# Seven projection tiles of a transformer layer, computed in pieces between the steps of its attention

### What does this kernel compute?

```python
def _even_mixer(h, hc, w_in, q_gain, k_gain, rpb, w_out, need_ctx):
    ...
    def project(t):
        qa, ka, va, qb, kb, vb = jnp.split(t @ w_in, EVEN_SPLITS, axis=-1)
        return (_rms_norm(_heads(qa, A_HEADS_2, HEAD_DIM), q_gain),
                _rms_norm(_heads(ka, A_KV_HEADS, HEAD_DIM), k_gain),
                _heads(va, A_KV_HEADS, HEAD_DIM),
                _heads(qb, B_HEADS_2, HEAD_DIM), _heads(kb, B_HEADS_2, HEAD_DIM), _heads(vb, B_HEADS_2, HEAD_DIM))
    ...
    ya = _dense_attention(qa.reshape(b, A_KV_HEADS, A_GROUP, length, HEAD_DIM), ka, va, kac, vac,
                          HEAD_SCALE).reshape(b, A_HEADS_2, length, HEAD_DIM)
    yb = _neighbourhood_attention(qb, kb, vb, kbc, vbc, rpb, HEAD_SCALE)
    y = _merge_heads(jnp.concatenate([ya, yb], axis=1)) @ w_out
    ...
```

### Which lines change?

Seven of the 18 tiles (the neighbourhood's queries and keys but for one) leave the input projection and become tiles of their own, each cut into four pieces. The 28 pieces are computed in steps 0 to 32 of the attention, between a step's first two transposes and the next step's scores, into the bank `STAT`; so the scores keep two banks instead of three. In steps 0 to 2 a piece stands in for matmuls that only kept the clock up. Since the projection's input lies in `HH` and `HL` until the pieces are done, the attention's outputs are kept whole in `BIG` and split into high and low parts in the last steps and after them, and the output projection takes its first two tiles chunk by chunk. The places of the probabilities, of one bias buffer and of the weight slabs move; the scaling of `X` on ScalarE moves from behind the attention into the projection; the normalisation of queries and keys and the turning of the values change places in it.

```diff
-                    order = [5, 14, 15, 16, 17, 4, 0, 1, 2, 3, 10, 11, 12, 13, 6, 7, 8, 9]
+                    order = [5, 4, 0, 1, 2, 3, 14, 15, 16, 17, 10]
...
+                    L["late_chunks"] = [6, 11, 7, 12, 8, 13, 9]
+                    L["late"] = [add("late", d["l0_w_in_2"], DC, [m * P], [TOK]) for m in L["late_chunks"]]
...
-            for x in [L["w_in"], L["ffn"][0][0]] + ([L["w_out"]] if blk == 0 else []):
+            for x in [L["w_in"], L["ffn"][0][0]] + ([L["w_out"]] if blk == 0 or l == 0 else []):
                 x.lead = 2
...
-        QK_CHUNKS, QK_AT, VALUES_AT = (4, 0, 1, 2, 3), 6, {2: (0, 1), 3: (2,), 4: (3,), 5: (4,)}
+        QK_CHUNKS, QK_AT, VALUES_AT = (4, 0, 1, 2, 3), 2, {7: (0, 1), 8: (2,), 9: (3,), 10: (4,)}
+
+        PIECES = 4
+
+        MIX_AT = {33: 0, 34: 1, 35: 2, 36: 3, 37: 4, 38: 5, 40: 6}
...
+                slots = ["T0", "T1", "G0", "G1", "T2", "G2"]
...
-                                  slots=[0, 1] + ([5 + p, 9 + p] if p else ["H7", "L7"]) + ["T0", "T1", "T2", 5],
+                                  slots=slots,
...
+                self.ring = 3 if self.diff else 2
...
+                self.pieces = {}
+                if "late" in L:
+                    pieces = [(x, c, i) for x, c in zip(L["late"], L["late_chunks"]) for i in range(PIECES)]
+                    self.pieces = {33 * i // len(pieces): piece for i, piece in enumerate(pieces)}
...
-                        rr.insert(2 if self.mla else len(rr), ("o", True, not self.diff, dict(step=c)))
+                        rr.insert(2 if self.mla else len(rr), ("o", True, self.mla, dict(step=c)))
...
+            def piece(x, i):
+
+                t, slot = x.t0, x.t0 % 2
+                if i == 0:
+                    pe.wait_ge(S.hi_ready, t + 1)
+                    pe.wait_ge(S.tile_free, t)
+                if i == 2:
+                    pe.wait_ge(S.lo_ready, t + 1)
+                for a, n, hi, ks in (((0, LAT, True, range(0, 5)),), ((0, LAT, True, range(5, 8)), (LAT, CTX, True, range(0, 4))),
+                                     ((LAT, CTX, True, range(4, 8)), (LAT, CTX, False, range(8))), ((0, LAT, False, range(8)),))[i]:
+                    for k in ks:
+                        if hi:
+                            mm(STAT[:, a:a + n], chunk_of(SPH, slot, DC, k), HH[:, k, a:a + n], k == 0, False)
+                            mm(STAT[:, a:a + n], chunk_of(SPH, slot, DC, k), HL[:, k, a:a + n], False, False)
+                        else:
+                            last = mm(STAT[:, a:a + n], chunk_of(SPL, slot, DC, k), HH[:, k, a:a + n], False, k == DC - 1)
+                if i == PIECES - 1:
+                    last.then_inc(S.tile_done, 1)
...
                     for e in range(2):
-                        if part == 0 and A.side(n, e) >= ring:
-                            pe.wait_ge(S.exp_done, A.side(n, e) - ring + 1)
+                        if part == 0 and A.side(n, e) >= A.ring:
+                            pe.wait_ge(S.exp_done, A.side(n, e) - A.ring + 1)
...
+                    if n in A.pieces:
+                        x, c, i = A.pieces[n]
+                        piece(x, i)
...
-                    if n < 3:
+                    if n < 3 and n not in A.pieces:
                         keep_clock(((13, 0, 0) if A.mla else (9, 7, 7) if A.diff else (8, 8, 0))[n], STAT if A.mla else AUX)
...
+                    turns_read()
                     pe.wait_ge(S.qk_ready, w.seen(S.qk_ready))
                     pe.wait_ge(S.swap_landed, 32)
                     attention(L["attention"], L)
...
+            def mix_natural(c):
+
+                parts = by_columns(HH[:, c, :], c + 2) if c >= 4 else [(slice(0, TOK), HH[:, c, :])]
+                for cols, dst in parts:
+                    last = act.activation(dst, shaped(big(c + 2 if c >= 4 else c)[:, cols], dst), ACT.Copy)
+                last.then_inc(S.mix_hi, w.one(S.mix_hi))
...
+                    if i == PIECES - 1:
+                        act.wait_ge(S.tile_done, x.t0 + 1)
+                        for cols, src in by_columns(STAT[:, 0:TOK], c):
+                            dst = big(c)[:, cols]
+                            last = act.activation(shaped(dst, src), src, ACT.Copy, scale=0.125 if c >= 10 else 1.0)
+                        last.then_inc(S.tile_free, 1)
...
+                    if A.pieces and n in MIX_AT:
+                        mix_natural(MIX_AT[n])
```

More of the change, by code:

```diff
@@ L128, in build @@
                 if l == 0:
-                    order = [5, 14, 15, 16, 17, 4, 0, 1, 2, 3, 10, 11, 12, 13, 6, 7, 8, 9]
+                    order = [5, 4, 0, 1, 2, 3, 14, 15, 16, 17, 10]
                     L["order"] = order
-                    L["w_in"] = add("w_in", d["l0_w_in_2"], DC, [m * P for m in order], [TOK] * 18)
+                    L["w_in"] = add("w_in", d["l0_w_in_2"], DC, [m * P for m in order], [TOK] * len(order))
+                    L["late_chunks"] = [6, 11, 7, 12, 8, 13, 9]
+                    L["late"] = [add("late", d["l0_w_in_2"], DC, [m * P], [TOK]) for m in L["late_chunks"]]
                 else:
@@ L191, in build, with chunks_of, chunk_of @@
         CKL = place("CKL", [P, 2, TOK], F32R, big0 + 12 * LAT * 4 + 2 * TOK * 4)
+        raw0 = at[0]
         RAW = [place(f"RAW{i}", [P, KMAX, P]) for i in range(2)]
+        sph0 = at[0]
         SPH = [place(f"SPH{i}", [P, KMAX, P], F32R) for i in range(2)]
+        spl0 = at[0]
         SPL = [place(f"SPL{i}", [P, KMAX, P], F32R) for i in range(2)]
+        GAPS = [place(f"GAP{i}", [P, TOK], F32, o + 4 * DC * P) for i, o in enumerate((raw0, sph0, spl0))]
+        assert 2 * (KMAX - DC) * P == TOK and sph0 - raw0 == 8 * KMAX * P
+        def chunks_of(buffers, slot, kc):
+            k0 = KMAX - kc if slot else 0
+            return buffers[slot][:, k0:k0 + kc, :]
+        def chunk_of(buffers, slot, kc, k):
+            return buffers[slot][:, (KMAX - kc if slot else 0) + k, :]
         pt0 = at[0]
@@ L237, in build @@
         assert 8 * CONVW <= 6272 and 6272 + 512 * 11 <= 4 * TOK * 4
-        BIAS = [[place(f"BIAS{r}{i}", [P, 4 * NEAR], F32, at0 + i * 16 * NEAR) for i in range(2)]
-                for r, at0 in enumerate((e0, big0 + 2 * TOK * 4))]
+        BIAS = [[place(f"BIAS{r}{i}", [P, 4 * NEAR], F32, o) for i, o in enumerate(places)]
+                for r, places in enumerate(((e0, e0 + 16 * NEAR), (big0 + 4 * TOK * 4, pt0 + 4 * LAT * 4)))]
         PTR = place("PTR", [P, 2 * NTC, LAT], F32, pt0)
@@ L598, in near_values @@
             return u + k if u < 3 else 3 * k
-        QK_CHUNKS, QK_AT, VALUES_AT = (4, 0, 1, 2, 3), 6, {2: (0, 1), 3: (2,), 4: (3,), 5: (4,)}
+        QK_CHUNKS, QK_AT, VALUES_AT = (4, 0, 1, 2, 3), 2, {7: (0, 1), 8: (2,), 9: (3,), 10: (4,)}
+        PIECES = 4
+        MIX_AT = {33: 0, 34: 1, 35: 2, 36: 3, 37: 4, 38: 5, 40: 6}
         SLOTS = {f"T{i}": TMP[i] for i in range(3)}
         SLOTS.update({f"E{i}": EXR[i] for i in range(3)})
-        SLOTS.update({f"H{c}": HHF[:, c, :] for c in range(4, 8)}, L7=HLF[:, 7, :])
+        SLOTS.update({f"G{i}": GAPS[i][:, :] for i in range(3)})
         SLOTS.update({c: big(c) for c in range(22)})
@@ L623, in attention_groups @@
             elif l == 0:
-                slots = ["T0", "T1", 5, "H4", "H5", "H6"]
+                slots = ["T0", "T1", "G0", "G1", 5, "G2"]
                 for p in range(4):
@@ L631, in attention_groups @@
                         add_group("plain" if seq[0] else "near", seq if seq[0] else (0, LAT, 0, 4), pair=p,
-                                  slots=[0, 1] + ([5 + p, 9 + p] if p else ["H7", "L7"]) + ["T0", "T1", "T2", 5],
+                                  slots=slots,
                                   maps=[(big(6 + p), big(10 + p), halves[e]) for e in range(2)],
-                                  v=[lambda j, c=64 * (2 * p + e): VTB[:, j, c:c + 64] for e in range(2)], rows=halves, dst=4 + p)
+                                  v=[lambda j, c=64 * (2 * p + e): VTB[:, j, c:c + 64] for e in range(2)], rows=halves, dst=6 + p)
             else:
@@ L753, in out_parts @@
             def out_parts(self, n, x, c):
-                G, blocks = self.steps[n]
-                if G["kind"] == "near":
-                    return [(slice(P * (u % 2), P * (u % 2) + P), grid_block(x[:, c, 0:LAT], u)) for u in (blocks[-1] - 1, blocks[-1])]
                 return [(slice(0, 256), x[:, c, self.out_cols(n)])]
@@ L764, in out_cols, with bank @@
                 return slice(at, at + 256)
+            def bank(self, n, e):
+                return PS[(2 * n + e) % self.ring]
             def scores(self, n, e, b=0):
@@ L769, in scores @@
                 nk = G["nj"] * P
-                ps = PS[e] if self.mla else PS[(2 * n + e) % 3]
+                ps = self.bank(n, e)
                 if self.mla:
@@ L847, in load @@
                 for c, m in pieces:
-                    sp.dma_start(RAW[slot][:, 0:x.kc, at:at + m], rows[:, :, c:c + m]).then_inc(S.slab_landed[slot], 16)
```

(96 more changed lines are left out.)

2 lines of the change are left out of this document (removed).

### What does the profiler show before the change?

How to read it: one execution, slowest core, us unless ns; L and a number is a source line. 1 busy time by engine, 2 the same in 40 slices (tenths; PEclk the granted TensorE clock), 3 DMA queues, 4 the chain that set the end, 5 groups by cost and what they waited for, 6 DMA issues and landing times.

```text
span 3561.4 us, 47397 instructions
## 1 busy us (share of the span) xinstructions
PE 3385.8 (95%) x18907; PEld 2755.0 (77%) x18907; DVE 2033.4 (57%) x3206; ACT 1310.7 (37%) x1974; POOL 426.7 (12%) x387
## 2 busy tenths in 40 slices
PE   7998999999999889999999889999999999999998
PEld 5776788888877667887887567888888866578886
DVE  3766456535557655868534756663555555564355
ACT  4346332212224454323233544321222545444233
POOL 2004450000000040000002541000000023200000
PEclk9999999999999999999999999999999999999999
DMA  5440133333322103546321112342432211123332
GB/s 188 139 136 13 43 59 120 131 99 126 125 62 72 48 2 107 189 160 202 105 58 42 25 37 61 110 138 90 130 128 68 57 36 32 32 77 99 96 100 73
DMA packets 477242, 321.87 MB, mean 90 GB/s; under 512 B 54872, under 2 KB 450558, under 8 KB 477024
## 3 DMA queue, kind: packets, MB, share of 16 engines
q1 hardware_dynamic: 467104, 304.13, 28.0%
q0 software_dynamic: 9920, 14.71, 1.6%
HBM read 313.20 MB, written 3.57 MB: 89 GB/s over the span
## 4 chain that ended last, share of the span: by engine, by line
PE 83%; DVE 8%; ACT 4%; issue 3%; DMA 1%; POOL 0%; SPq 0%; DVEq 0%; ACTq 0%; POOLq 0%
PE PS L1077 79%; PE PS L1389 3%; DVE CPROD L2707 2%; DVE TMP L2470 1%; DVE HL L2454 1%; DVE TMP L3008 1%; ACT BIG L1906 1%; DVE ATT L2541 1%; DMA RAW<-in_w_in 1%; ACT TMP L1832 1%; ACT SPH L1697 0%; DMA XSTG<-in_x 0%; ACT HH L1835 0%; ACT PTR L1884 0%; DVE CACC L2786 0%
## 5 line engine op out<-in xcount | busy, mean ns | idle before, releaser
L1077 PE MATMUL PS<-HH,SPH 128*128 128x512 f32 (+1 forms) x3424 | 1171.6, 355 | 32.5 <-ACT HH L1835 11.9
L1077 PE MATMUL PS<-HL,SPH 128*128 128x512 f32 (+1 forms) x3424 | 1132.8, 354 | 7.7 <-DVE HL L2454 7.4
L1077 PEld LDWEIGHTS PS<-HH,SPH 128*128 128x128 f32 x3424 | 650.0, 190 | 146.5 <-issue 34.2
L1077 PE MATMUL PS<-HH,SPL 128*128 128x512 f32 (+1 forms) x3424 | 737.0, 355 | 0.0
L1077 PEld LDWEIGHTS PS<-HL,SPH 128*128 128x128 f32 x3424 | 641.7, 190 | 101.6 <-DVE HL L2454 15.5
L2302 DVE TENSOR_TENSOR SPL<-RAW,SPH 128x1024 fp32r<-128x1024 f32 (+3 forms) x367 | 458.2, 1249 | 370.1 <-ACT SPH L1697 369.9
L1077 PEld LDWEIGHTS PS<-HH,SPL 128*128 128x128 f32 x3424 | 578.0, 190 | 97.8 <-issue 7.2
L1697 ACT ACTIVATE SPH<-RAW 128x1024 fp32r<-128x1024 f32 (+3 forms) x367 | 393.2, 1071 | 574.8 <-PE PS L1077 499.9
L1077 PE MATMUL PS<-MH,SPH 128*128 128x512 f32 (+1 forms) x1056 | 361.4, 355 | 0.8 <-ACT SPH L1697 0.8
L1077 PE MATMUL PS<-ML,SPH 128*128 128x512 f32 (+1 forms) x1056 | 358.6, 354 | 0.0
L2642 DVE SCALAR_TENSOR_TENSOR X<-PS,MOD,X 128x512 f32<-128x512 f32 (+1 forms) x144 | 95.3, 661 | 370.9 <-PE PS L1077 369.1
(11 more groups left out here) (339 smaller groups left out, 3555.3 us busy)
## 6 DMA issues: line engine op xcount, KB each, us to landing
MS<-in_mod_turned SPq DMA_DIRECT2D x144, 512.0 KB, 5.3
RAW<-in_l_w_up SPq DMA_DIRECT2D x88, 512.0 KB, 3.9
RAW<-in_w_gate SPq DMA_DIRECT2D x44, 512.0 KB, 4.2
RAW<-in_w_val SPq DMA_DIRECT2D x44, 512.0 KB, 4.2
RAW<-in_w_down SPq DMA_DIRECT2D x32, 704.0 KB, 4.8
RAW<-in_l_w_down SPq DMA_DIRECT2D x32, 704.0 KB, 4.7
RAW<-in_w_in SPq DMA_DIRECT2D x40, 512.0 KB, 4.4
MS<-in_w_mod SPq DMA_DIRECT2D x32, 512.0 KB, 4.7
```

The source lines that it names most:

```text
L1077: return pe.matmul(o, a, b, start=start, stop=stop)
```

### How fast was the old version?

| | before |
|---|---|
| time of the profiled execution | 3563.23 us |
| its span | 3561.4 us |
| TensorE matmul busy | 3385.8 us (95%) |
| VectorE busy | 2033.4 us (57%) |
| ScalarE busy | 1310.7 us (37%) |
| GpSimd busy | 426.7 us (12%) |
| mean granted clock of TensorE | 0.992 |

### What happened to the run time?

The edit hardly moved the run time (+0.31%).

The changed kernel takes 3577.26 us (median of seven runs, 3573.17 to 3579.41), against 3565.99 us for the kernel before beside it: 1.0031 times as long, with a 95% interval from 1.002 to 1.0043. It is 11 us slower, where 12 us faster was forecast. The profiled execution took 3576.55 us.

A forecast was written before the change was run, and what follows sets the result against it. The prediction took TensorE to bound the changed stretch and summed -58.6 + 40 + 8 - 2 + 1 (turned values read just before the attention) to about -12 us, giving 3554 us, range 3542 to 3568.

The forecast's parts named there:

- the seven tiles leave the projection for 58.6 us: Input projection, bound by TensorE: seven tiles at 8.37 us each leave it, taking 58.6 us off the path.
- 36 us of idle time: Attention, both halves: TensorE's open idle time, the most the pieces can hide in apart from replaced fillers; about half filled.
- the other 40 us of pieces: Attention, both halves: the part of the pieces' time that does not hide and is put back, 40 us.
- the missing bank at 8 us: Last steps without a piece: waiting for both exponentials, with high and low parts now made there, costs 8 us.
- the exponentials: Neighbourhood half, one step's chain: 0.78 us, then an unlabelled 0.62, transposes 0.63 and scores 1.11.
- +23 us was forecast: Dense half: 17 pieces, 36 us, of which about 13 hide, above all in the pipeline's fill.
- +17 was forecast: Neighbourhood half: 11 pieces, 23 us, of which about 6 hide.
- a piece behind the transposes is mostly added to the loop: Neighbourhood half: idle time is mostly before the transposes, so a piece behind them is added more often than hidden.
- forecast at 2 us less: Output projection: its first chunks can start while the last is still being split, about 2 us less.
- The strongest way to the other side: Attention: two-bank ring serialises every step, pieces hide nowhere, 40 steps take 0.4 us more; 3581 us. Slower by over 0.2%: 0.17.

### Why was the prediction wrong?

**The main cause of the loss is the bank taken from the scores' ring.** With three banks, a step's scores needed only the first exponential of the step before to be done; with two they need both. ScalarE does the second exponential behind copies of transposes that TensorE must make first, so scores, maximum, two exponentials and copies become one loop. With the two banks put into the kernel before, and nothing else, it took 3651.3 instead of 3564.2 us: TensorE's wait for exponentials in the attention rose from 5.7 to 65.2 us, and its clock fell to 0.85 on the mean. The other way round, with the changed kernel's ring loosened in the neighbourhood half alone, it took 3562.2 instead of 3577.3 us. The Trainium skill says in "Perfetto Trace Analysis", under Matmuls, that independent matmul groups should rotate through PSUM banks so that the reading of one overlaps the next group's matmuls. The trace agrees: one bank less in the rotation raised the wait for that reading by 59.5 us.

**That the seven tiles leave the projection for 58.6 us was right.** The projection fell from 167.9 to 109.3 us.

**The step that failed is the one that took 36 us of idle time as a fixed room, of which the pieces would fill about half.** The forecast put the other 40 us of pieces into the loop, and priced the missing bank at 8 us together with the splits that moved, in the last steps only. It had read a step's chain as "the exponentials", 0.78 us; but that is one side's, and the other side's is missing from the chain because three banks let the scores go on without it. With two banks and no pieces every stretch of the attention grew: the dense steps from 93.7 to 140.3 us, steps 20 to 32 from 53.8 to 77.1, steps 32 to 39 from 30.5 to 46.6. In the changed kernel the attention grew by 63.3 us (192.6 to 256.0), which is more than the 58.6 us freed, and 34.4 us of TensorE's time in it are still idle, against 36.2 before: waits for exponentials now make up 20.4 us of it, where they were 5.7. With the matmuls of the pieces left out but for one a tile, these waits rose to 67.8 us and the attention, in a single execution, got longer, 263 us against 256. So a large part of the pieces stands in waits that the missing bank itself made.

**By parts.** In the dense half +23 us was forecast and +32.3 came. There the bank by itself costs at least 27 us: of the 140.3 us that the kernel before took with two banks, at a mean clock of 0.86, the clock can explain at most 19.6, and with three banks it took 93.7. In the neighbourhood steps with pieces +17 was forecast and +17.1 came, and a looser ring did not shorten them (70.5 against 70.9 us): here the pieces by themselves fill the step, and the forecast's reasoning, that a piece behind the transposes is mostly added to the loop, fits. In the steps behind the last piece 8 us were forecast and 13.8 came up to the output projection. With the scores of the neighbourhood half in four halves of the two banks these steps fell by 14.5 us, to 41.0 us against 41.7 in the kernel before, and the kernel to 3562.2 us, level with the kernel before. The high and low parts are still made in the last steps there, so of the 8 us for bank and splits together the bank is the part that counts. That run moves the total most directly: the loss of 11 us is no larger than what the ring costs in these last steps, clock included.

**What the forecast left out is the clock.** All of the attention had run at the full 2.4 GHz; behind the last piece, where the scores wait for both exponentials, the granted clock was 0.82 on the mean, so parts of the stretch ran at 1.2 GHz. Six filler matmuls in each of these steps brought it to 1.00, the stretch from 55.5 to 50.1 us, and the kernel from 3577.3 to 3570.5 us, although they are pure extra work. The clock is thus a part of the loss, and it fell with the waits: with the ring loosened it was 0.96 there. The Trainium skill has such a case in "TensorE: Matmul & The Clock Gate", section "A second HAM failure mode: psum-queue depth-cycling": short idle times between matmul groups that cycle through PSUM make the clock go back and forth between its two levels. The trace agrees: with two banks alone the mean clock of the attention was 0.85, and with filler between the groups it was 0.99.

**The output projection was forecast at 2 us less and took 6.2 us more.** Its first two tiles now hold both weight buffers until they are done, so the third tile's split and the wait behind it leave TensorE idle for 3.7 us, and the stretch's mean clock was 0.96 instead of 1.00. Done tile by tile as before it took 75.2 instead of 80.0 us, but the kernel 3574.4 us, only 2.8 us less and with overlapping intervals: the stretch in front of it, where the last chunk's split then stands bare, grew by 2.8 us. As a cause of the loss it is small.

**The strongest way to the other side, as it was named, was this one:** a two-bank ring that serialises the steps. It was priced as 59 us of pieces that hide in nothing and 0.4 us more a step. The outcome is nearer to it than to the forecast, but with the parts the other way round: counted first, by the kernel before with two banks and nothing else, the ring alone makes up at least 44 of the attention's 63.3 us, and the pieces add at most 19 on top of it.

**What stays open** is the split between bank and pieces in the dense half. Most of its scores are 768 wide and need a bank of 1024 columns each, and pieces beside a looser ring weren't tried there. How the tail's loss divides between bare waiting and the half clock is open too: at least 5.4 of its 13.8 us go with the clock.

### What carries over to other kernels?

A buffer taken from a ring is missing in every step of the loop: price it by writing down what the next step then has to wait for, and follow that through each engine's order of work. Idle time in a trace is no fixed room to move work into when the same change alters what makes it. The cheapest test before building the whole is to take the buffer away alone and read one wait.

### What did the runs show of the hardware?

Work taken away made TensorE's stretch longer here: with the pieces emptied the attention took 263.05 us at a mean clock of 0.88 (one execution), with them 255.95 us at 0.95. Filler that computes nothing made it shorter: in the kernel before with two banks the attention fell from 278.69 us at a mean clock of 0.85 to 255.69 us at 0.99 when eight matmuls stood in each step from the fourth on.
